# Small experts multiplied in fp32 straight from the loaded weight block, in four column tiles of 32 tokens

## The chip, the cores and the metric

The kernel runs on one core of a Trainium2 chip. The metric is the device time of one execution in microseconds (us). Before the change three runs gave 1251.96, 1253.52 and 1254.34 us, median 1253.52.

## What is computed

A trunk of two encoder layers on 256 tokens of 1024 channels, everything in float32. Each layer is a token mixer (three groups of attention heads) and a channel mixer, each followed by a layer norm. The channel mixer of layer 0 is a dense SwiGLU, that of layer 1 is a mixture of 8 experts, of which each token takes the best two:

```python
def swiglu(x, w_gate, w_up, w_down):
    return (jax.nn.silu(x @ w_gate) * (x @ w_up)) @ w_down

def moe_swiglu(x, w_router, w_gate, w_up, w_down):
    logits = (x @ w_router).astype(jnp.float32)
    top_v, top_i = lax.top_k(logits, TOP_K)
    gates = jax.nn.softmax(top_v, axis=-1)
    combine = jnp.sum(jax.nn.one_hot(top_i, N_EXPERTS, dtype=jnp.float32) * gates[..., None], axis=-2)
    out = jnp.zeros_like(x)
    for e in range(N_EXPERTS):
        out = out + combine[..., e:e + 1].astype(x.dtype) * swiglu(x, w_gate[e], w_up[e], w_down[e])
    return out
```

An expert's inner width is 3584. With the given inputs the eight experts get 2, 0, 235, 0, 18, 1, 0 and 256 tokens.

## The kernel before

**Blocks.** All weights pass through the core in blocks of 1 MB (`UNIT` = 2048 floats on each of 128 partitions). The sync queue loads block n into slot n mod 6 of `raw` (`load`). An expert has 42 blocks: for each of 7 chunks of 512 inner columns two of gate and two of up (each half of the 1024 input channels), then 14 of down (256 inner rows each).

**Splitting.** A product is made in fp32r, with each operand cut in a high part (rounded to fp32r) and a low part (the rest). ScalarE makes `w_hi` from `raw` (`split_hi`, L672), VectorE `w_lo` = `raw` - `w_hi` (`split_lo`, L945), each in 3 slots. `split_hi` of block n waits until TensorE has used block n-3 (`unit_used`); the slot of `raw` is free for block n+6 when `w_lo` of block n is made (`lo_done`).

**Large and small experts.** An expert with more than 64 tokens (`SMALL`) is large: all 256 tokens go through it, as two tiles of 128, with three products for each piece (`column_units` and `row_units`: lines 1485, 1486 and 1543 or 1571), 24 matmuls of 128 x 512 a block. An expert with 1 to 64 tokens is small: its tokens are gathered by a product with a selection matrix (`gather`, L1866), and since they are at most 64, their high and low parts stand side by side in one stationary tile of 128 columns (`xs`, `hs`). A block then takes 8 matmuls, four with `w_hi` and four with `w_lo` (`small_columns` L1902, `small_rows` L1915). The upper 64 partitions of the result (from the low parts) are copied by ScalarE (L843) and added to the lower 64 by VectorE (L1326, L1332), which also multiplies silu(gate) by up (L1336); the product is transposed on TensorE in four tiles (`small_transposes`, L1888), split again (L854, L1343), and the outputs go back to the tokens through `scatter` (L1924), two fp32r matmuls for each of four quarters.

**The order.** Two large and three small experts make one `TRIO`; `interleaved(2, 3)` writes out the order of its 84 large and 126 small blocks by hand. Behind each large block come one or two small ones where the small are due. Counted from that list, the small blocks stand in 72 stretches between large ones, 54 of two blocks and 18 of one; the densest runs are five or six times "two small, one large"; four large blocks end the list. The engines all follow this list. Each engine is in order, and semaphores carry the dependences.

Of the kernel before, what the change touches and what calls it, by code (L numbers as in the profile page):

```python
# [39 lines left out]
SMALL = P // 2  # L40
MAX_LARGE = TOP * SEQ // (SMALL + 1)
# [84 lines left out]
assert all(u % NR == 0 and u % NH == 0 for u in (U_TRIO, U_PAIR, U_REST)) and F_DENSE % CW == 256  # L126
# [50 lines left out]
def encoder(nc, x, w_in, w_out, beta_mix, diff_lambda, diff_norm_g, na_rpb, ln1_g, ln1_b, ln2_g, ln2_b,  # L177
            ffn_w_gate, ffn_w_up, ffn_w_down, moe_w_router, moe_w_gate, moe_w_up, moe_w_down, table, out):
    ctx = ExitStack()
    with ctx:  # L180
# [58 lines left out]
        with ExitStack() as s:  # L239
            hT_hi = sb("hT_hi", [P, F_EXP // P, SEQ], F32R, scope=s)  # L240
            hT_lo = sb("hT_lo", [P, F_EXP // P, SEQ], F32R, scope=s)
            xs = sb("xs", [P, KT, P], F32R, scope=s)
            hs = sb("hs", [P, NF, P], F32R, scope=s)
            hid_s = sb("hid_s", [P, 2, CW], scope=s)
            sel = sb("sel", [P, NT, P], scope=s)
            selT = sb("selT", [P, NT, P], F32R, scope=s)
# [100 lines left out]
        sel_ready = sem("sel_ready")  # L347
        s_gate = sem("s_gate")
        s_up = sem("s_up")
        s_half = sem("s_half")  # L350
        s_silu = sem("s_silu")
        s_hid = sem("s_hid")
        s_psum = sem("s_psum")
        s_hi = sem("s_hi")
        s_lo = sem("s_lo")
        gather_psum = sem("gather_psum")
        g_hi = sem("g_hi")
        g_lo = sem("g_lo")
        selT_psum = sem("selT_psum")
        selT_in = sem("selT_in")  # L360
        y_hi = sem("y_hi")
        y_lo = sem("y_lo")
# [6 lines left out]
        yo_hi = hs[:, NF // 2 - 2:NF // 2 + 6, :].rearrange("p k t -> p (k t)")  # L369
        yo_lo = hs[:, NF // 2 + 6:NF, :].rearrange("p k t -> p (k t)")  # L370

        def small_out(units):

            return 2 if units is REST else 6

# [113 lines left out]
        def _(sp):  # L489
# [3 lines left out]
            def load(n, src, off=0):  # L493

                if n >= NR:
                    sp.wait_ge(lo_done, n - NR + 1 + off)
                k = src.shape[1]
                sp.dma_start(raw[:, n % NR, :].rearrange("p (k n) -> p k n", k=k), src).then_inc(raw_in[n % NR], 16)
# [27 lines left out]
            def expert_block(n, e, kind, c, part, off=0):  # L526
# [6 lines left out]
                load(n, src.rearrange("o (k p) n -> p (o k) n", p=P), off)  # L533

            def expert_loads(units, e_large, e_small, off, again=None):

                experts = {}
                for u, (who, i, kind, c, part) in enumerate(units):
                    if (who, i) not in experts:
                        at = sp.snap(e_large + i if who == "L" else e_small + i)  # L540
                        experts[who, i] = sp.value_load(work[0:1, bass.ds(at, 1)], min_val=0, max_val=NE - 1)
                        if u == 0:
                            first_at = at
                            if again is not None:
                                with sp.If(again > 0):
                                    for v, (_, _, *block) in enumerate(units[0:FIRST_UNITS]):
                                        expert_block(BASE_MOE + v, experts[who, i], *block, off)
                    if again is not None and (who, i, kind, c) == (*units[0][0:2], "down", 0):
                        experts[who, i] = sp.value_load(work[0:1, bass.ds(first_at, 1)], min_val=0, max_val=NE - 1)
                    if u >= FIRST_UNITS:  # L550
                        expert_block(BASE_MOE + u, experts[who, i], kind, c, part, off)
# [11 lines left out]
            with sp.If(n_trio > 0):  # L563
                with sp.Fori(0, n_trio) as r:
                    expert_loads(TRIO, r, sp.snap(n_large + r), 0)
            with sp.If(n_pair > 0):
                with sp.Fori(0, n_pair) as r:
                    expert_loads(PAIR, sp.snap(n_trio * 2 + r), sp.snap(n_large + n_trio * 3 + r),
                                 sp.snap(n_trio * U_TRIO + r * U_PAIR), sp.snap(n_trio + r))
            with sp.If(n_rest > 0):  # L570
                with sp.Fori(0, n_rest) as i:
                    expert_loads(REST, 0, sp.snap(n_large + n_trio * 3 + n_pair + i),
                                 sp.snap(n_trio * U_TRIO + n_pair * U_PAIR + i * U_REST), sp.snap(n_trio + n_pair + i))
            sp.wait_ge(lo_done, sp.snap(n_trio * U_TRIO + n_pair * U_PAIR + n_rest * U_REST + (BASE_MOE - NR + 1)))
# [89 lines left out]
        def _(act):  # L664
            act.dma_start(tab[:, 0:P], table[:, 0:P]).then_inc(ident_in, 16)

            def split_hi(n, off=0, use=0):

                act.wait_ge(raw_in[n % NR], 16 * (n // NR + 1) + use)
                if n >= NH:  # L670
                    act.wait_ge(unit_used, n - NH + 1 + off)
# [155 lines left out]
            for n in range(NH):  # L827
                split_hi(BASE_MOE + n)

            def gathered(item):  # L830

                act.wait_ge(gather_psum, item + 1)
                nc.scalar.activation(xs[:, :, 0:SMALL], bank[:, 5, :].rearrange("p (k j) -> p k j", j=SMALL),
                                     ACT.Copy).then_inc(g_hi, 1)

            def small_half(c, kind, cs, used):

                act.wait_ge(unit_used, used)
                if kind == "up":
                    act.wait_ge(s_gate, cs + (c + 1))  # L840
                elif c > 1:
                    act.wait_ge(s_up, cs + (c - 1))
                nc.scalar.activation(hid_s[SMALL:P, c % 2, :], bank[SMALL:P, 6 if kind == "gate" else 7, :],  # L843
# [7 lines left out]
            def small_hidden_hi(c, cs):  # L851

                act.wait_ge(s_psum, cs + (c + 1))
                nc.scalar.activation(hs[:, 4 * c:4 * c + 4, 0:SMALL],  # L854
                                     bank[:, 5, 0:4 * SMALL].rearrange("p (k j) -> p k j", j=SMALL),
                                     ACT.Copy).then_inc(s_hi, 1)
# [15 lines left out]
            def outputs_hi(units, used):  # L872

                act.wait_ge(unit_used, used)
                for ch in range(2):
                    nc.scalar.activation(yo_hi[:, ch * CW:(ch + 1) * CW], bank[:, small_out(units) + ch, :], ACT.Copy).then_inc(y_hi, 1)

            def run_units(units, off, use, large, small, more):

                fix = act.snap if units is not TRIO else int  # L880
                n_units = len(units)
# [3 lines left out]
                for u, (who, i, kind, c, part) in enumerate(units):  # L885
# [13 lines left out]
                    if (who, kind, c) == ("S", "down", N_DOWN - 1):  # L899
                        outputs_hi(units, off + (n + 1))  # L900
                    if u + NH < n_units:
                        split_hi(n + NH, off, use)
                    else:
                        with act.If(more):
                            split_hi(n + NH, off, use)
# [4 lines left out]
                    if who == "S" and (kind, part) == ("up", 0) and c > 0:  # L910
                        small_hidden_hi(c - 1, cs)
                    if (who, kind, c) == ("S", "down", 0):
                        small_hidden_hi(NCH - 1, cs)
# [4 lines left out]
            with act.If(n_trio > 0):  # L918
                with act.Fori(0, n_trio) as r:
                    run_units(TRIO, 0, 0, 0, 0, n_pair + n_rest > 0)  # L920
            with act.If(n_pair > 0):
                with act.Fori(0, n_pair) as r:
                    run_units(PAIR, act.snap(n_trio * U_TRIO + r * U_PAIR), act.snap(n_trio * use_trio + r * use_pair),
                              act.snap(n_trio * 2 + r), act.snap(n_trio * 3 + r), r + 1 < act.snap(n_pair + n_rest))
            with act.If(n_rest > 0):
                with act.Fori(0, n_rest) as i:
                    run_units(REST, act.snap(n_trio * U_TRIO + n_pair * U_PAIR + i * U_REST),
                              act.snap(n_trio * use_trio + n_pair * use_pair + i * use_rest),
                              0, act.snap(n_trio * 3 + n_pair + i), i + 1 < n_rest)
# [3 lines left out]
        def _(dve):  # L933
# [376 lines left out]
            def gathered(item):  # L1310

                dve.wait_ge(g_hi, item + 1)
                nc.vector.tensor_tensor(xs[:, :, SMALL:P], bank[:, 5, :].rearrange("p (k j) -> p k j", j=SMALL),
                                        xs[:, :, 0:SMALL].bitcast(F32), ALU.subtract).then_inc(g_lo, 1)
# [6 lines left out]
            def small_gate(c, cs):  # L1321

                if c > 1:
                    dve.wait_ge(s_psum, cs + (c - 1))
                dve.wait_ge(s_half, cs * 2 + (2 * c + 1))
                nc.vector.tensor_tensor(hid_s[0:SMALL, c % 2, :], bank[0:SMALL, 6, :], hid_s[SMALL:P, c % 2, :],  # L1326
                                        ALU.add).then_inc(s_gate, 1)

            def small_up(c, cs):

                dve.wait_ge(s_half, cs * 2 + (2 * c + 2))
                nc.vector.tensor_tensor(bank[0:SMALL, 7, :], bank[0:SMALL, 7, :], hid_s[SMALL:P, c % 2, :],  # L1332
                                        ALU.add).then_inc(s_up, 1)
                dve.wait_ge(s_up, cs + (c + 1))
                dve.wait_ge(s_silu, cs + (c + 1))
                nc.vector.tensor_tensor(hid_s[0:SMALL, c % 2, :], hid_s[0:SMALL, c % 2, :], bank[0:SMALL, 7, :],  # L1336
                                        ALU.mult).then_inc(s_hid, 1)

            def small_hidden_lo(c, cs):

                dve.wait_ge(s_hi, cs + (c + 1))
                at = slice(4 * c, 4 * c + 4)
                nc.vector.tensor_tensor(hs[:, at, SMALL:P], bank[:, 5, 0:4 * SMALL].rearrange("p (k j) -> p k j", j=SMALL),  # L1343
                                        hs[:, at, 0:SMALL].bitcast(F32), ALU.subtract).then_inc(s_lo, 1)
# [8 lines left out]

            def outputs_lo(units, item):

                for ch in range(2):
                    dve.wait_ge(y_hi, item * 2 + (ch + 1))
                    nc.vector.tensor_tensor(yo_lo[:, ch * CW:(ch + 1) * CW], bank[:, small_out(units) + ch, :],
                                            yo_hi[:, ch * CW:(ch + 1) * CW].bitcast(F32), ALU.subtract).then_inc(y_lo, 1)
# [26 lines left out]
            def run_units(units, off, large, small, done, more):  # L1386
# [4 lines left out]
                gathers = gathers_behind(units)  # L1391
                if -1 in gathers:
                    gathered(fix(small + gathers[-1]))

                def add_outputs(u):

                    which = {}
                    for at, (v, who, i, q) in enumerate(adds):
# [6 lines left out]
                        same = [a[3] for a in adds[0:at]]  # L1405
# [6 lines left out]
                for u, (who, i, kind, c, part) in enumerate(units):  # L1412
# [12 lines left out]
                    if (who, kind, c) == ("S", "down", N_DOWN - 1):  # L1425
                        outputs_lo(units, fix(small + i))
                    if u + NH < n_units:
                        split_lo(BASE_MOE + u + NH, off)
                    else:
                        with dve.If(more):  # L1430
                            split_lo(BASE_MOE + u + NH, off)
# [4 lines left out]
                    if who == "S" and (kind, part) == ("up", 0) and c > 0:  # L1436
                        small_hidden_lo(c - 1, cs)
# [616 lines left out]
```

## Time and profile before

| | |
|---|---|
| median of three runs | 1253.52 us |
| profiled execution | 1252.83 us |
| its span, first to last instruction | 1250.5 us |
| TensorE (PE) busy | 1197.7 us, 96% |
| PE weight loads (PEld) | 982.4 us, 79% |
| VectorE (DVE) | 903.3 us, 72% |
| ScalarE (ACT) | 705.9 us, 56% |
| mean granted TensorE clock | 0.985 |
| bytes moved | 300.09 MB, 240 GB/s over the span |

### The profile page before, as it was taken

Reading aid. Unit: us, or ns where it says so; the run is one execution under the profiler, and the core shown is the slowest. Engines: PE = TensorE matmul, PEld = TensorE weight load, DVE = VectorE, ACT = ScalarE, POOL = GpSimd, SP = SyncE. Lnnn points to the kernel's source line nnn. Section 1 sums busy time; section 2 is a strip of 40 time slices with the busy share of each in tenths; the row PEclk is TensorE's granted clock in tenths of the full one; section 3 lists DMA queues with packets and bytes.
Section 4 is the critical chain, followed back from the end, with each engine's and each line's share of the span. In section 5 each row is a group of like instructions: output and inputs, shape, how many; then the busy total and the mean of one; then the engine's idle time right before and its main releaser. Section 6 shows DMA issues by size and latency. Waiting matters only on the chain.

```text
span 1250.5 us, 14906 instructions
## 1 busy us (share of the span) xinstructions
PE 1197.7 (96%) x5824; PEld 982.4 (79%) x5824; DVE 903.3 (72%) x844; ACT 705.9 (56%) x722; POOL 46.0 (4%) x45
## 2 busy tenths in 40 slices
PE   7999999999999995899999999999999999999995
PEld 6778778888777784788888888888888888887884
DVE  4886745553668757588888778878876798887675
ACT  4566444443346550667676556676765576766550
POOL 3000200000130000000000000000000000000000
PEclk9999999999999996899999999999999999999998
DMA  9933375655575001989988888998988899887960
GB/s 302 333 119 102 101 225 172 200 175 172 167 211 185 1 1 31 341 303 334 310 303 296 302 308 273 338 326 293 332 301 314 273 317 322 297 308 285 345 244 37
DMA packets 126785, 300.09 MB, mean 240 GB/s; under 512 B 4938, under 2 KB 7128, under 8 KB 126704
## 3 DMA queue, kind: packets, MB, share of 16 engines
q1 hardware_dynamic: 124304, 291.52, 67.2%
q0 software_dynamic: 2112, 6.87, 2.2%
q8 instruction: 50, 0.82, 0.3%
q10 hardware_dynamic: 288, 0.63, 0.1%
q14 instruction: 31, 0.25, 0.1%
HBM read 297.88 MB, written 1.12 MB: 239 GB/s over the span
## 4 chain that ended last, share of the span: by engine, by line
PE 88%; DVE 4%; DMA 3%; ACT 2%; POOL 2%; issue 2%; SPq 0%; POOLq 0%; DVEq 0%; ACTq 0%
PE bank L1485 20%; PE bank L1486 20%; PE bank L1902 12%; PE bank L1543 11%; PE bank L1915 6%; PE bank L1571 5%; DMA raw<-in_w_in 3%; PE bank L1650 2%; PE bank L1759 2%; PE bank L1744 1%; ACT w_hi L672 1%; DVE w_lo L945 1%; PE bank L1882 1%; POOL rstd L633 1%; PE bank L1866 1%
## 5 line engine op out<-in xcount | busy, mean ns | idle before, releaser
L945 DVE TENSOR_TENSOR w_lo<-raw,w_hi 128x2048 fp32r<-128x2048 f32 x273 | 620.0, 2288 | 248.8 <-ACT w_hi L672 247.6
L672 ACT ACTIVATE w_hi<-raw 128x2048 fp32r<-128x2048 f32 x275 | 521.8, 1916 | 272.9 <-PE bank L1543 138.9
L1485 PE MATMUL bank<-w_hi,xT_hi 128*128 128x512 f32 (+1 forms) x832 | 327.0, 394 | 18.4 <-ACT w_hi L672 12.2
L1486 PE MATMUL bank<-w_hi,xT_lo 128*128 128x512 f32 (+1 forms) x832 | 321.7, 388 | 0.0
L1485 PEld LDWEIGHTS bank<-w_hi,xT_hi 128*128 128x128 f32 x832 | 157.4, 189 | 50.8 <-issue 16.6
L1486 PEld LDWEIGHTS bank<-w_hi,xT_lo 128*128 128x128 f32 x832 | 157.6, 189 | 30.2
L1543 PE MATMUL bank<-w_lo,xT_hi 128*128 128x512 f32 (+1 forms) x640 | 168.3, 386 | 0.0
L1543 PEld LDWEIGHTS bank<-w_lo,xT_hi 128*128 128x128 f32 x640 | 117.9, 188 | 25.8 <-DVE w_lo L945 2.3
L1485 PE MATMUL bank<-w_hi,hT_hi 128*128 128x512 f32 x312 | 122.0, 391 | 2.0 <-issue 2.0
L1486 PE MATMUL bank<-w_hi,hT_lo 128*128 128x512 f32 x312 | 121.5, 389 | 0.0
L1902 PE MATMUL bank<-w_hi,xs 128*128 128x512 f32 x336 | 93.0, 398 | 0.0
L1902 PE MATMUL bank<-w_lo,xs 128*128 128x512 f32 x336 | 90.1, 390 | 0.0
L1571 PE MATMUL bank<-w_lo,hT_hi 128*128 128x512 f32 x312 | 83.4, 389 | 0.0
L1902 PEld LDWEIGHTS bank<-w_lo,xs 128*128 128x128 f32 x336 | 63.1, 188 | 13.6
L1902 PEld LDWEIGHTS bank<-w_hi,xs 128*128 128x128 f32 x336 | 61.0, 188 | 12.1
L1485 PEld LDWEIGHTS bank<-w_hi,hT_hi 128*128 128x128 f32 x312 | 58.6, 188 | 14.7 <-issue 2.6
L1571 PEld LDWEIGHTS bank<-w_lo,hT_hi 128*128 128x128 f32 x312 | 58.6, 188 | 12.2
L1486 PEld LDWEIGHTS bank<-w_hi,hT_lo 128*128 128x128 f32 x312 | 58.6, 188 | 12.0
L1650 PE MATMUL bank<-w_lo,xT_hi 128*128 128x512 f32 x192 | 52.3, 395 | 0.0
L633 POOL TENSOR_TENSOR rstd<-var_eps,tab 128x1 f32<-128x1 f32 x8 | 12.2, 1524 | 1061.1 <-DVE var_eps L1103 1061.1
L1915 PE MATMUL bank<-w_hi,hs 128*128 128x512 f32 x168 | 46.3, 398 | 0.0
L1915 PE MATMUL bank<-w_lo,hs 128*128 128x512 f32 x168 | 45.0, 390 | 0.0
(203 smaller groups left out, 1081.0 us busy)
## 6 DMA issues: line engine op xcount, KB each, us to landing
raw<-in_moe_w_gate SPq DMA_DIRECT2D x70, 1024.0 KB, 5.5
raw<-in_moe_w_up SPq DMA_DIRECT2D x70, 1024.0 KB, 5.6
raw<-in_moe_w_down SPq DMA_DIRECT2D x70, 1024.0 KB, 5.4
raw<-in_w_in SPq DMA_DIRECT2D x24, 1024.0 KB, 9.4
raw<-in_ffn_w_gate SPq DMA_DIRECT2D x11, 1024.0 KB, 5.1
raw<-in_ffn_w_up SPq DMA_DIRECT2D x11, 1024.0 KB, 5.2
raw<-in_ffn_w_down SPq DMA_DIRECT2D x11, 1024.0 KB, 4.9
raw<-in_w_out SPq DMA_DIRECT2D x8, 1024.0 KB, 5.5
```

Of the source, the lines that this page charges most:

```text
L633: nc.gpsimd.tensor_tensor(rstd[:, tt:tt + 1], var_eps[:, tt:tt + 1], const("minus_half")[:, 0:1], ALU.pow).then_inc(rstd_ready, 1)
L672: nc.scalar.activation(w_hi[:, n % NH, :], raw[:, n % NR, :], ACT.Copy).then_inc(hi_done, 1)
L945: nc.vector.tensor_tensor(w_lo[:, n % NH, :], raw[:, n % NR, :], w_hi[:, n % NH, :].bitcast(F32), ALU.subtract).then_inc(lo_done, 1)
L1485: nc.tensor.matmul(o, hi, wh, start=start, stop=False)
L1486: nc.tensor.matmul(o, lo, wh, start=False, stop=False)
L1543: ins = nc.tensor.matmul(o, xh[:, kt, t], wl[:, k, :], start=False, stop=kt == KT - 1)
L1571: ins = nc.tensor.matmul(bank[:, banks[2 * tt + ch], :], xh[:, 2 * i + k, t], wl[:, 2 * k + ch, :], start=False, stop=i == last and k == 1)
L1650: ins = nc.tensor.matmul(o, xT_hi[:, kt, t], wl[:, k, :], start=False, stop=kt == KT - 1)
L1744: ins = nc.tensor.transpose(bank[:, 4, j * P:(j + 1) * P], prob[:, ga % 2, i, kt * P:(kt + 1) * P], ident)
L1759: ins = nc.tensor.matmul(bank[:, 5, col:col + HD], probT[:, ga % 2, i * NT + kt, :], proj[:, kt, v0 + h * HD:v0 + (h + 1) * HD], start=(kt ...
L1902: ins = nc.tensor.matmul(bank[:, b, :], xs[:, kt, :], wv[:, k, :], start=kt == 0 and ready is None, stop=kt == KT - 1 and ready is not None)
L1915: ins = nc.tensor.matmul(bank[:, b0 + ch, :], hs[:, 2 * i + k, :], wv[:, 2 * k + ch, :], start=i == 0 and k == 0 and ready is None, stop=i ...
```

## The change

`SMALL` goes from 64 to 32. With the given token counts the same experts are large and small, so the same `TRIO` order runs. For a small expert's blocks the splits are left out on ScalarE and VectorE; TensorE waits for the load itself and reads `raw` as fp32. The four 128-row pieces of a block go to four column tiles of the array: piece k multiplies 32 stationary columns (the gathered tokens' channels of that piece) and writes partitions 32k to 32k+31 of one PSUM bank. The four partial sums are added afterwards: ScalarE copies the upper 64 partitions as before, VectorE adds them to the lower 64 and then adds the two halves of 32 (one add more for gate and one for up in each chunk). In the down blocks the four tiles are two channel halves by two row pieces; `scatter` adds the two row pieces itself, by a selection matrix that holds the tokens four times, in one fp32 matmul over 64 partitions for each quarter. `xs`, `hs`, `yo` and `selT` are plain fp32 now, and their low parts are gone. Only large blocks pass through `w_hi` and `w_lo`, whose three slots they now have alone. A slot of `raw` that held a small block is free when TensorE has used it (`unit_used`), one that held a large block when `w_lo` is made, as before.

```diff
-SMALL = P // 2
+SMALL = P // 4
...
+                def free(u):
+
+                    v = u - NR
+                    if v >= 0 and units[v][0] == "L":
+                        return lo_done, BASE_MOE + ahead[v] + 1 + off_l
+                    if v >= 0 or again is not None:
+                        return unit_used, BASE_MOE + v + 1 + off
+                    return lo_done, BASE_MOE + v + 1
...
+            def large_split(at, o, off, use):
+
+                n, m = BASE_MOE + at[o], BASE_MOE + o
+                act.wait_ge(raw_in[n % NR], 16 * (n // NR + 1) + use)
+                if o >= NH:
+                    act.wait_ge(unit_used, BASE_MOE + at[o - NH] + 1 + off)
...
-                nc.vector.tensor_tensor(hid_s[0:SMALL, c % 2, :], bank[0:SMALL, 6, :], hid_s[SMALL:P, c % 2, :],
-                                        ALU.add).then_inc(s_gate, 1)
+                h = hid_s[:, c % 2, :]
+                nc.vector.tensor_tensor(h[0:P // 2], bank[0:P // 2, 6, :], h[P // 2:P], ALU.add).then_inc(s_gate_pair, 1)
+                dve.wait_ge(s_gate_pair, cs + (c + 1))
+                nc.vector.tensor_tensor(h[0:SMALL], h[0:SMALL], h[SMALL:2 * SMALL], ALU.add).then_inc(s_gate, 1)
...
-                    if u + NH < n_units:
-                        split_lo(BASE_MOE + u + NH, off)
-                    else:
-                        with dve.If(more):
-                            split_lo(BASE_MOE + u + NH, off)
+                    if u in at[0:-NH]:
+                        large_split(at, at.index(u) + NH, off, off_l)
...
+            def small_block(n, use):
+
+                pe.wait_ge(raw_in[n % NR], 16 * (n // NR + 1) + use)
+                return raw[:, n % NR, :].rearrange("p (k n) -> p k n", k=4)
+
+            def small_columns(n, part, b, use):
+
+                w = small_block(n, use)
+                for k in range(4):
+                    ins = nc.tensor.matmul(bank[k * SMALL:(k + 1) * SMALL, b, :], xs[:, part * 4 + k, :], w[:, k, :],
+                                           start=part == 0, stop=part == 1)
                 ins.then_inc(unit_used, 1)
...
+            def small_rows(n, i, b, use):
+
+                w = small_block(n, use)
+                for ch in range(2):
+                    for k in range(2):
+                        g = 2 * ch + k
+                        ins = nc.tensor.matmul(bank[g * SMALL:(g + 1) * SMALL, b, :], hs[:, 2 * i + k, :], w[:, 2 * k + ch, :],
+                                               start=i == 0, stop=i == N_DOWN - 1)
                 ins.then_inc(unit_used, 1)
...
                 tt, ch = q // 2, q % 2
-                for y, stop in ((yo_hi, False), (yo_lo, True)):
-                    ins = nc.tensor.matmul(bank[:, SCATTER_BANKS[q], :], selT[:, tt, :], y[:, ch * CW:(ch + 1) * CW],
-                                           start=not stop, stop=stop)
-                ins.then_inc(scatter_psum, 1)
...
+                half = slice(ch * 2 * SMALL, (ch + 1) * 2 * SMALL)
+                nc.tensor.matmul(bank[:, SCATTER_BANKS[q], :], selT[half, tt, :], yo[half, :],
+                                 start=True, stop=True).then_inc(scatter_psum, 1)
```

## Rows read from the trace of the kernel before

**Rows 1.** Busy time by stretch: window, length, engines (instructions), PEclk, DMA share, GB/s.

```profile
0.00:500.00 500.00, 464.81 (x2478) 382.43 (x2478) 317.56 (x442) 230.58 (x361) 42.98 (x43) 0.98 0.48 156
500.00:1237.00 737.00, 732.94 (x3346) 600.00 (x3346) 576.51 (x389) 475.29 (x361) 0.00 (x0) 0.99 0.85 300
1237.00:1250.50 13.50, 0.00 (x0) 0.00 (x0) 9.25 (x14) 0.00 (x0) 3.02 (x2) 0.66 0.22 83
```

**Rows 2.** Waits between 500 and 1240 us: who waited for whom, us, times, longest.

```profile
DVE w_lo L945 <- ACT w_hi L672: 142.6, 81, 5.3
ACT w_hi L672 <- PE bank L1543: 92.3, 38, 5.0
ACT w_hi L672 <- PE bank L1571: 72.0, 25, 5.7
...
PE bank L1485 <- ACT w_hi L672: 9.4, 1, 9.4
...
PEld bank L1543 <- DVE w_lo L945: 2.3, 8, 0.4
```

**Rows 3.** The chain that ended last, 500 to 1250 us: start, us, instructions.

```profile
525.47 3.63 PE bank L1902 x16
...
580.80 2.04 PE bank L1902 x8
```

**Rows 4.** The same stage by line and form: xcount, busy us, mean ns, idle before.

```profile
L945 DVE TENSOR_TENSOR w_lo<-raw,w_hi 128x2048 fp32r<-128x2048 f32 x206 | 466.6, 2287 | 139.0 <-ACT w_hi L672 138.2
L672 ACT ACTIVATE w_hi<-raw 128x2048 fp32r<-128x2048 f32 x205 | 387.7, 1916 | 169.0 <-PE bank L1543 92.3 <-PE bank L1571 72.0 <-PE bank L1915 3.0
...
L843 ACT ACTIVATE hid_s<-bank 64x512 f32<-64x512 f32 x42 | 25.0, 595 | 1.2
...
L1326 DVE TENSOR_TENSOR hid_s<-bank,hid_s 64x512 f32<-64x512 f32 x21 | 14.3, 683 | 0.7
...
L1924 PE MATMUL bank<-hs,selT 128*128 128x512 f32 x24 | 6.8, 407 | 0.0
```

**Rows 5.** TensorE in order of time, into and out of a tile mode (start, us).

```profile
102.91 0.84 PE L1650 MATMUL bank<-w_lo,xT_hi 128*128 128x512 f32 x3
103.68 0.39 PE L1490 MATMUL bank<-qk_hi 64*128 64x256 f32 x2
103.91 0.29 PE L1491 MATMUL bank<-qk_lo,qk_hi 64*128 64x256 f32 x2
104.02 0.28 PE L1492 MATMUL bank<-qk_hi,qk_lo 64*128 64x256 f32 x2
...
555.65 0.46 PE L1888 MATMUL bank<-tab,hid_s 64*128 64x64 f32 x4
556.03 0.50 PE L1485 MATMUL bank<-w_hi,xT_hi 128*128 128x512 f32 x1
```

**Rows 6.** Single instructions by line: duration ns min/median/max, first and last start.

```profile
L1866 PEld LDWEIGHTS bank<-sel,xtok x32: 187/192/192, 516.0 to 519.6; 128*128 128x128 f32 x32
L1866 PE MATMUL bank<-sel,xtok x32: 217/275/275, 516.3 to 519.7; 128*128 128x64 f32 x32
...
L1888 PE MATMUL bank<-tab,hid_s x84: 221/223/272, 555.6 to 1151.2; 64*128 64x64 f32 x84
...
L1882 PE MATMUL bank<-tab,row x112: 270/272/273, 543.7 to 1143.5; 128*128 128x128 f32 x112
...
L1902 PE MATMUL bank<-w_lo,xs x336: 387/389/398, 526.2 to 1137.5; 128*128 128x512 f32 x168
```

**Rows 7.** Busy time in stretches of 10 us, columns as in Rows 1.

```profile
500.00:510.00 10.00, 6.63 (x21) 5.34 (x22) 5.96 (x5) 5.74 (x3) 0.00 (x0) 0.63 1.05 391
...
570.00:580.00 10.00, 10.00 (x47) 8.28 (x46) 8.35 (x6) 6.85 (x5) 0.00 (x0) 1.00 1.01 349
...
1210.00:1220.00 10.00, 10.00 (x46) 8.28 (x45) 6.86 (x5) 5.85 (x5) 0.00 (x0) 1.00 0.33 106
```

**Rows 8.** DMA issues: line, queue, xcount, KB each, median us from issue to landing.

```profile
raw<-in_moe_w_gate SPq DMA_DIRECT2D x70, 1024.0 KB, 5.5
```

More of the change, by code:

```diff
@@ L125 @@
            for units in (TRIO, PAIR, REST))
-assert all(u % NR == 0 and u % NH == 0 for u in (U_TRIO, U_PAIR, U_REST)) and F_DENSE % CW == 256
+LARGE_AT = {name: [u for u, unit in enumerate(units) if unit[0] == "L"]
+            for name, units in (("trio", TRIO), ("pair", PAIR), ("rest", REST))}
+L_TRIO, L_PAIR = len(LARGE_AT["trio"]), len(LARGE_AT["pair"])
+assert all(u % NR == 0 for u in (U_TRIO, U_PAIR, U_REST)) and L_TRIO % NH == 0 and L_PAIR % NH == 0 and F_DENSE % CW == 256
 TABLE = {}
@@ L366, in encoder, with large_before @@
         out_done = sem("out_done")
[L369 to L370 removed]
         def small_out(units):
             return 2 if units is REST else 6
+        def large_before(units):
+            return [sum(1 for unit in units[0:u] if unit[0] == "L") for u in range(len(units))]
         def scatter_units(units, i):
@@ L870, in large_hidden_hi, with small_outputs, run_units @@
                                      bank[:, 4, :].rearrange("p (k t) -> p k t", t=P), ACT.Copy).then_inc(e_hi, 1)
-            def outputs_hi(units, used):
+            def small_outputs(units, used):
                 act.wait_ge(unit_used, used)
-                for ch in range(2):
-                    nc.scalar.activation(yo_hi[:, ch * CW:(ch + 1) * CW], bank[:, small_out(units) + ch, :], ACT.Copy).then_inc(y_hi, 1)
-            def run_units(units, off, use, large, small, more):
+                nc.scalar.activation(yo[:], bank[:, small_out(units), :], ACT.Copy).then_inc(y_in, 1)
+            def run_units(units, at, off, use, large, small):
                 fix = act.snap if units is not TRIO else int
-                n_units = len(units)
+                for o in range(min(NH, len(at))):
+                    large_split(at, o, off, use)
                 gathers = gathers_behind(units)
@@ L1384, in add_small, with run_units @@
                 add_output(k, q, bank[:, SCATTER_BANKS[q], :])
-            def run_units(units, off, large, small, done, more):
+            def run_units(units, at, off, off_l, large, small, done):
                 fix = dve.snap if units is not TRIO else int
@@ L1390, in run_units @@
                 adds = additions(units)
-                gathers = gathers_behind(units)
-                if -1 in gathers:
-                    gathered(fix(small + gathers[-1]))
+                for o in range(min(NH, len(at))):
+                    large_split(at, o, off, off_l)
                 def add_outputs(u):
                     which = {}
-                    for at, (v, who, i, q) in enumerate(adds):
+                    for k, (v, who, i, q) in enumerate(adds):
                         if v != u:
@@ L1404, in add_outputs @@
                                                            max_val=DUMMY if who == "S" else NE - 1)
-                        same = [a[3] for a in adds[0:at]]
+                        same = [a[3] for a in adds[0:k]]
                         dve.wait_ge(added, done + (len(same) - same[::-1].index(q) if q in same else 0))
@@ L1890, in small_transposes @@
                 ins.then_inc(s_psum, 1)
-            def small_columns(n, part, b, off):
-                nk = KT // 2
-                pe.wait_ge(hi_done, off + (n + 1))
-                for w, ready in ((w_hi, None), (w_lo, lo_done)):
-                    if ready is not None:
-                        pe.wait_ge(lo_done, off + (n + 1))
-                    wv = w[:, n % NH, :].rearrange("p (k n) -> p k n", k=nk)
-                    for k in range(nk):
-                        kt = part * nk + k
-                        ins = nc.tensor.matmul(bank[:, b, :], xs[:, kt, :], wv[:, k, :],
-                                               start=kt == 0 and ready is None, stop=kt == KT - 1 and ready is not None)
-                ins.then_inc(unit_used, 1)
@@ L1938, in bank5_read @@
                     if made["small"]:
-                        pe.wait_ge(s_lo, fix(small * NCH + made["small"]))
+                        pe.wait_ge(s_in, fix(small * NCH + made["small"]))
                     if made["sel"]:
@@ L1942, in bank5_read @@
                     if made["gather"]:
-                        pe.wait_ge(g_lo, fix(small + made["gather"]))
+                        pe.wait_ge(g_in, fix(small + made["gather"]))
                     pe.wait_ge(added, done + made["adds"])
```

205 lines of the change are left out of this document (92 added, 113 removed).

## The prediction

> **What bounds the kernel now.** I read the busy time by stretch first, to find the stage that the change touches. The experts take the stretch from 500 to 1237 us, and there TensorE is busy for 732.94 of 737 us at a granted clock of 0.99; the 500 us before hold none of the changed code, the 13.5 us behind are the last norm and the store [rows 1]. Then the waits of the stage: ScalarE's splits wait for TensorE (164 us together), VectorE's for ScalarE (142.6 us), and TensorE waits for a split 9.4 us once, at the start, and 2.3 us in eight small pieces [rows 2]. So the splits are not late anywhere; they lie under TensorE's work. Last the chain: it runs through TensorE, and shows the small blocks by themselves, 16 matmuls (two blocks) in 3.63 us, 8 in 2.04 us where the row includes a step out of something else [rows 3]. That is 0.227 us a matmul. What TensorE does is what the stage costs; 126 fewer splits on the two other engines are worth nothing by themselves.
>
> **What is removed.** 126 small blocks at 8 matmuls of 0.227 us: 1008 x 0.2269 = 228.7 us of TensorE [rows 3]. Further 126 splits of 1.916 us on ScalarE and of 2.287 us on VectorE [rows 4], 241 and 288 us, all hidden today.
>
> **What takes its place, the duration of one record.** A block takes 4 matmuls in plain fp32, each two records. The trace has no fp32 matmul with 512 columns. From below: a record costs as an fp32r one, 0.227 us. From above: the gather's records move 64 columns and start (519.7 - 516.3)/31 = 0.110 us apart [rows 6], so 512 columns cost at most 8 x 0.110 = 0.88 us. Between them: transposes in fp32 take 221 ns with 64 columns and 272 ns with 128, that is 0.80 ns a column [rows 6], where fp32r goes at 227/512 = 0.44. This is nearly two passes, and the gather's shortest record (217 ns, the one that waits for no weights) lies by the 64-column transpose. I take two passes: 0.453 us a record, 0.907 us for the two of a matmul.
>
> **Do the four column tiles run side by side?** From below none do: 4 x 0.907 = 3.63 us a block, twice of today's 1.81. From above all do: 0.907 us a block. No row shows column tiles. The nearest rows are the attention scores, on two row tiles (64 rows each) of the array. There the code issues all three matmuls of one head (L1490, L1491, L1492) and then the three of the other, yet the trace shows L1490 twice, then L1491 twice, then L1492 twice, and the pairs of 256 columns are 0.11 us apart [rows 5], the time of one. So two tiles run side by side at full rate, and the array takes the second tile's work ahead of the first tile's rest. What differs here is that four different pieces of 512 columns stream in at once, where the row tiles read half the partitions each. I take full overlap, 126 x 0.907 = 114.3 us.
>
> The Trainium skill, "TensorE: Matmul & The Clock Gate", section "Part 3: Packing small matmuls", states that matmuls start and end strictly in program order. The scores' rows do not agree with this: records of both tiles alternate where the code has them one tile after the other. By that rule the change would come out slower (the first rival); by the rows it gains. The same section gives a measured speedup of 2.38 for three column tiles of 32 with 512 columns; scaled to four (3.17) a block would be an estimated 1.14 us and the sum below 30 us higher.
>
> **Changing the tile mode.** The row tiles' first pair ends 0.32 us after the last 128 x 128 matmul (103.75 to 104.07) where a later pair takes 0.11; the first L1485 after the small transposes ends 0.42 us behind them (556.11 to 556.53), where 0.227 is usual [rows 5]. So 0.2 us in and 0.2 us out. The small blocks stand in 72 stretches: 72 x 0.40 = 28.8 us. Below it could be near nothing where the entry's weight loads run ahead, above 0.6 us: 43 us. The 21 small transposes are an excursion today and stay one (from column into row tiles), at nothing more; gathers keep their count and their 128-column weight loads, which set their pace.
>
> **Scatter.** 24 matmuls of 0.227 us become 12 of 0.907 us, and in six places the mode changes to 64 rows: -5.4 + 10.9 + 2.4 = +7.9 us.
>
> **The rest, at nothing, and the cover.** VectorE adds two more times per chunk, 42 x 0.683 us = 29 us [rows 4], against 288 us of splits that go. The chain behind a chunk's last up block is a copy of 0.60 us, three VectorE operations of 0.68 us and at worst one split of 2.29 us ahead of them: 4.9 us. TensorE needs the result at the next chunk's up block; between them lie two small gate blocks and at least one large block, 1.8 + 24 x 0.227 = 7.3 us. Covered, by 2.4 us even then; without it, some 2 us in 21 places. The large blocks have the three split slots alone, so ScalarE may split three large blocks ahead: with more lead than now. If TensorE never waited for small splits before, nothing is gained there either.
>
> **The sync queue.** A load behind a small block now waits for TensorE to use that block, where before it waited for a split made up to three blocks earlier. Queued behind this load are all later ones. But the load is for the sixth block on, and a load lands 5.5 us after its issue [rows 8]; five blocks of TensorE work are at least 15 us. What is late next is the bandwidth. 210 blocks of 1.049 MB are 220.2 MB; over 737 - 77 = 660 us that is 334 GB/s, against 300 now. The queue reached 391 GB/s with empty slots, and 349 in a full stretch [rows 7], so at 349 to 391 the transfers take 563 to 631 us, less than 660. Within a dense run (two small, one large: 1.81 + 5.44 + 0.40 = 7.65 us) 411 GB/s would be needed. At 360 GB/s six such groups are 52.4 us of transfer for 45.9 us of TensorE; six slots hold back most of the 6.5 us. I add 5 us for all of these runs, 0 to 30 as its ends.
>
> **Sum**, on the profiled execution's 1252.83 us: -228.7 + 114.3 + 28.8 + 7.9 + 5 = -72.7, so 1180 us. The median of the runs is 0.7 us above that execution, which I leave out.
>
> **Rivals.**
> (a) *Tiles overlap only by two* (or the streams get half the rate, or a record takes 0.88 us): the two records of one tile must run one after the other, and if the next tile may start only behind them, a block takes 4 x 0.453 = 1.81 us, as today. Nothing is gained, and mode changes and scatter cost 37 us: 1290 us. This is the case of the other sign. It decides from a block time of 228.7 - 36.7 = 192 us / 126 = 1.52 us on. For it: four streams over all 128 partitions are in no row. Against: the scores' order. Chance 0.14.
> (b) *No overlap*: 457 us for the blocks, +228 + 37: 1518 us. Chance 0.06.
> (c) *Partial overlap*, 1.15 to 1.45 us a block: +31 to +68 on the forecast, 1211 to 1248 us. Chance 0.13.
> (d) *One pass a record*: 0.453 us a block, 57 us less: the stage would need 600 us of TensorE and 563 to 631 us of transfer, so they collide; 1130 to 1150 us. For it: nothing but that fp32r costs this; against it the transposes' slope. Chance 0.07.
> (e) *Bandwidth binds*: at 330 GB/s sustained, 667 us of transfer and some 10 us behind the last one, 1195 to 1215 us. For it: DMA shares of 1.01 already now. Chance 0.09.
> My forecast, full overlap with two passes, 1165 to 1195 us: chance 0.51.
> That the experts fall otherwise into large and small is excluded by the counts.
>
> **Range and chances.** Forecast, (c), (d) and (e) hold 0.80; (a) and (b) stay out. The range is then 1130 to 1250 us; that of the likeliest case alone is 1165 to 1195. Differences within 0.2% (2.5 us) are what the runs can't tell from no change. Faster by more: 0.78 (0.51 + 0.13 + 0.07 + 0.09, less 0.02 for the edge of (c)); same 0.02; slower 0.20.
>
> **What would show it.** In the profile after: the small blocks' records twice 504 in number, about 0.45 us apart within a tile, with four of them starting within some 0.05 us; two small blocks in 1.8 us on the chain; L1485 behind them 0.2 us late; 84 splits instead of 210; the DMA share near 1 in dense runs and TensorE's waits for `raw` at a few us. Records of a block that start one after the other, 0.45 us apart, would be (a), 0.9 us apart per matmul (b). The prediction is wrong at its root if plain fp32 streams at another rate, or the column tiles share one stream.

## The result and the profile after

The changed kernel takes 1375.64 us (median of 4 runs, 1372.67 to 1377.97) against 1252.78 us before: 1.098 times the time, 95% interval 1.096 to 1.100. It is slower by 123 us where 1180 us was forecast. The profiled execution took 1376.39 us, with a span of 1374.4.

Busy time by stretch, after, columns as in Rows 1:

```profile
0.00:500.00 500.00, 466.58 (x2478) 384.03 (x2478) 316.93 (x439) 230.23 (x361) 42.94 (x43) 0.98 0.48 155
...
500.00:1361.00 861.00, 700.43 (x3346) 452.96 (x3346) 312.96 (x280) 238.17 (x232) 0.00 (x0) 0.89 0.71 257
...
1361.00:1374.40 13.40, 0.00 (x0) 0.00 (x0) 9.21 (x14) 0.00 (x0) 3.02 (x2) 0.62 0.22 83
```

Against [rows 1] the first 500 us and the tail are as before; the expert stage grew from 737 to 861 us. Its TensorE is not the bound any more: it is busy 700 of 861 us, 161 us idle, and at a mean granted clock of 0.89. VectorE fell from 577 to 313 us and ScalarE from 475 to 238, as they should. The transfers run at 257 GB/s and a share of 0.71, less than before. No engine and no queue is full, so the engines must be waiting for each other in turn.

The waits of that stage, all engines, after:

```profile
DVE w_lo L1339 <- ACT w_hi L856: 527.7, 78, 17.7
ACT w_hi L856 <- DMA raw<-in_moe_w_gate: 168.4, 26, 15.3
ACT w_hi L856 <- DMA raw<-in_moe_w_up: 168.2, 28, 10.2
ACT w_hi L856 <- DMA raw<-in_moe_w_down: 153.7, 25, 20.1
...
PE bank L1882 <- DVE hT_lo L1385: 89.5, 14, 10.0
...
PE bank L1901 <- DVE hid_s L1353: 30.8, 7, 5.8
...
PE bank L1901 <- DVE acc L1379: 17.3, 2, 8.9
```

In [rows 2] ScalarE's splits waited for TensorE. Now 79 of the 84 wait for a load, 490 us together, and VectorE waits behind them. TensorE never waits for a load itself; it waits for small pieces of VectorE's work: the low part of a transposed tile (`hT_lo`), a sum (`hid_s`), an addition to the output (`acc`). Those pieces take 0.7 us each. The greater part of its waiting, 95.0 us, is that of the large experts' transposes. One such place in the chain that ended last, start and us:

```profile
591.01 0.99 PE bank L1901 x8
592.00 0.36 PE bank L1888 x4
592.36 1.04 PE bank L1901 x8
593.40 0.02 issue
593.42 9.14 DMA raw<-in_moe_w_up
602.56 0.02 issue
602.58 1.92 ACT w_hi L856
604.50 0.02 issue
604.52 2.29 DVE w_lo L1339
606.81 0.61 DVE hT_lo L1385
607.42 0.14 issue
607.56 1.09 PE bank L1882 x4
608.65 1.86 PE bank L1901 x8
```

This is to be read upwards from the row of the transposes (607.56). TensorE's transposes write a bank of which `hT_lo` has still to be read; in VectorE's queue `hT_lo` stands behind a split, the split waits for ScalarE's, that one for a load, and the load was issued only when TensorE had finished a small block (593.40) and with it freed the slot. The load took 9.14 us, the two splits and `hT_lo` another 5. TensorE had one large block to do, until 599.02, and then stood still for 8.54 us:

```profile
598.18 0.84 PE L1543 MATMUL bank<-w_lo,xT_hi 128*128 128x512 f32 x3
607.56 1.09 PE L1882 MATMUL bank<-tab,row 128*128 128x128 f32 x4 [8.54 <-DVE hT_lo L1385]
```

The same time on ScalarE shows a high part of a tile right behind the split, which the VectorE operation above needs:

```profile
602.58 1.91 ACT L856 ACTIVATE w_hi<-raw 128x2048 fp32r<-128x2048 f32 x1 [6.10 <-DMA raw<-in_moe_w_up]
604.51 0.60 ACT L897 ACTIVATE hT_hi<-bank 128x512 fp32r<-128x512 f32 x1
```

### The profile page after: what moved, and what is told of

Read it like the earlier page. It is cut to its first block, busy times and chain, and to the rows that moved or that the text cites. A ratio compares the mean times of both kernels' runs of the same rounds, so it can differ in the third digit from the quotient of the medians.

```text
span 1374.4 us, 14529 instructions
## 1 busy us (share of the span) xinstructions
PE 1167.0 (85%) x5824; PEld 837.0 (61%) x5824; DVE 639.1 (46%) x730; ACT 468.4 (34%) x593; POOL 46.0 (3%) x45
## 4 chain that ended last, share of the span: by engine, by line
PE 58%; DMA 19%; DVE 11%; ACT 6%; issue 3%; POOL 2%; SPq 1%; DVEq 0%; POOLq 0%; ACTq 0%
PE bank L1485 14%; PE bank L1486 13%; DMA raw<-in_moe_w_up 8%; PE bank L1543 6%; PE bank L1901 6%; DMA raw<-in_moe_w_gate 5%; ACT w_hi L856 4%; DMA raw<-in_moe_w_down 4%; DVE w_lo L1339 4%; PE bank L1571 4%; PE bank L1911 3%; PE bank L1650 2%; PE bank L1759 2%; PE bank L1882 1%; DMA raw<-in_w_in 1%
## 5 line engine op out<-in xcount | busy, mean ns | idle before, releaser
L1339 DVE TENSOR_TENSOR w_lo<-raw,w_hi 128x2048 fp32r<-128x2048 f32 x84 | 192.5, 2291 | 527.7 <-ACT w_hi L856 527.7
L1485 PE MATMUL bank<-w_hi,xT_hi 128*128 128x512 f32 (+1 forms) x832 | 341.3, 412 | 20.4 <-ACT w_hi L856 9.1
L1486 PE MATMUL bank<-w_hi,xT_lo 128*128 128x512 f32 (+1 forms) x832 | 329.3, 397 | 0.0
L856 ACT ACTIVATE w_hi<-raw 128x2048 fp32r<-128x2048 f32 x84 | 160.7, 1914 | 494.4 <-DMA raw<-in_moe_w_gate 168.4
L1485 PEld LDWEIGHTS bank<-w_hi,xT_hi 128*128 128x128 f32 x832 | 162.8, 196 | 102.2 <-issue 61.9
L970 DVE TENSOR_TENSOR w_lo<-raw,w_hi 128x2048 fp32r<-128x2048 f32 x63 | 144.2, 2290 | 107.5 <-ACT w_hi L691 107.1
L691 ACT ACTIVATE w_hi<-raw 128x2048 fp32r<-128x2048 f32 x65 | 124.6, 1918 | 101.3 <-PE bank L1543 46.6
L1901 PE MATMUL bank<-raw,xs 128*32 128x512 f32 x672 | 105.8, 727 | 53.6 <-DVE hid_s L1353 30.8
L1485 PE MATMUL bank<-w_hi,hT_hi 128*128 128x512 f32 x312 | 128.3, 411 | 6.1 <-issue 6.1
L1882 PE MATMUL bank<-tab,row 128*128 128x128 f32 x112 | 23.9, 352 | 95.0 <-DVE hT_lo L1385 89.5
L1882 PEld LDWEIGHTS bank<-tab,row 128*128 128x128 f32 x112 | 16.4, 178 | 104.1 <-issue 95.0
L1901 PEld LDWEIGHTS bank<-raw,xs 128*32 128x32 f32 x672 | 16.6, 120 | 94.0 <-issue 49.2
```

What stands on the lines that cost most here:

```text
L691: nc.scalar.activation(w_hi[:, n % NH, :], raw[:, n % NR, :], ACT.Copy).then_inc(hi_done, 1)
L856: nc.scalar.activation(w_hi[:, m % NH, :], raw[:, n % NR, :], ACT.Copy).then_inc(hi_done, 1)
L970: nc.vector.tensor_tensor(w_lo[:, n % NH, :], raw[:, n % NR, :], w_hi[:, n % NH, :].bitcast(F32), ALU.subtract).then_inc(lo_done, 1)
L1339: nc.vector.tensor_tensor(w_lo[:, m % NH, :], raw[:, (BASE_MOE + at[o]) % NR, :], w_hi[:, m % NH, :].bitcast(F32), ALU.subtract).then_inc( ...
L1485: nc.tensor.matmul(o, hi, wh, start=start, stop=False)
L1486: nc.tensor.matmul(o, lo, wh, start=False, stop=False)
```

## The experiments

**How far ahead a large block is split.** The change splits a large block when the third large block before it is in turn. In the mixed list that is 7 to 9 places ahead in 70 of 81 cases, and 6 slots hold only six. Theory A: that split stands at the head of two in-order queues and waits for a load whose slot TensorE has still to free, while what TensorE needs next stands behind it in the same two queues. Theory B: a small block's slot is simply freed too late. The edit, the same on both engines, with `LEAD` = 3 (4 to 7 in later runs; these also have one wait of VectorE on its own last addition). It keeps the rule of the third large block before as a second bound; the splits ahead of the first block, which follow the same function, are left out here:

```diff
+        def split_behind(at, o):
+
+            return max(at[o] - LEAD, at[o - NH] if o >= NH else -1)
...
-                    if u in at[0:-NH]:
-                        large_split(at, at.index(u) + NH, off, use)
+                    for o in [o for o in range(len(at)) if split_behind(at, o) == u]:
+                        large_split(at, o, off, use)
```

> The changed kernel, with one thing altered: a large block is split when the block three places before it in the list is in turn, as in the kernel before, and not when the third large block before it is (7 to 9 places ahead in 70 of 81 cases, which is beyond the six slots of raw). Theory A, the split stands at the head of ScalarE's and VectorE's queues and waits for a load whose slot TensorE frees only by work that needs those same queues: with the split within three places the stalls vanish and the time is that of TensorE's work, 1170 to 1200 us. Theory B, the loads as such come too late, since the slot of a small block is freed three blocks later than before and 6 slots are too few: little changes, 1330 to 1375 us. Theory C, the small blocks in column tiles or the lower clock are the cost: also above 1300 us.

Measured: 1175.72 us (1173.84 to 1178.12), ratio 0.937, interval 0.936 to 0.939. The loss is gone and a gain stands in its place. With so short a lead TensorE does wait for ScalarE's splits at times, 18.9 us in 10 places, where with four places it is 9.3 us once, at the start of the stage; and in the stretch of 520 to 1100 us it is idle for 12 us and not 1.

> As the run with three places, but each large block is split four places ahead where the third large block before it is done by then (and one wait of VectorE on its own last addition more). Theory A: at the split, the newest load it can wait for was released two blocks of TensorE ago, some 5 us, a little less than a load takes; 1185 to 1230 us. Theory B: no different from three places, above 1330 us.

Measured: 1160.62 us in one execution. The expectation of 1185 to 1230 us was wrong: nothing was lost by the fourth place. The same kernel again, in four executions:

> The changed kernel with the splits at most four places ahead, now timed against the kernel before. By the one look: 1158 to 1164 us, ratio 0.925 to 0.930.

Measured: 1164.26 us (1162.9 to 1165.04), ratio 0.929, interval 0.927 to 0.930.

> As the run with three places, but five places ahead. Theory A: the load that the split waits for was released only one block of TensorE ago, so each large block holds both queues for a few us; 1230 to 1320 us, between the run with four places and the changed kernel. Theory B: as with three and four places, above 1330 us.

Measured: 1161.8 us, one execution. This expectation was wrong too. ScalarE's splits wait 271 us for loads, and TensorE waits 2 us in all for what stands behind them: a split that waits does no harm as long as TensorE has work that needs neither queue.

> Splits of large blocks at most six places ahead (three, four and five gave 1175.7, 1160.6 and 1161.8 us). The load of the sixth block on needs the slot of the block that is in turn, so the split now waits for TensorE's present block and for the whole load behind it. Theory A: the queues are held for a load's time, but TensorE needs nothing more than that block of them: some tens of us slower than five places, 1170 to 1230 us. Theory B (slots and loads alone decide, not the place of the split): as with five places, 1160 us.

Measured: 1188.83 us, one execution.

> Seven places ahead: the split stands in the queues ahead of work that TensorE needs before it can free the slot for the load that the split waits for, except where the queue gets round it. The changed kernel differs only in the places where the third large block is 8 or 9 places on (52 of 81). Theory A: most of the loss is back, 1250 to 1350 us, the changed kernel being 1375. Theory B: still 1160 us.

Measured: 1229.92 us, one execution, a little below what was expected. From 5 places to 6 it costs 27 us, from 6 to 7 another 41 us, and the changed kernel's rule, with its 8 and 9, 146 us more. Four executions of one of these kernels differ by 2 to 5 us, so these steps are real, and the 1 us between four and five places is not. The same matmuls, loads and slot rules in all of them: only the place of the splits in two queues differs, and that one wait. Nothing of this is left for theory B. The stretch of 520 to 1100 us shows it, columns as in Rows 1. With at most four places (the timed run):

```profile
520.00:1100.00 580.00, 579.14 (x3069) 388.42 (x3068) 289.11 (x257) 215.67 (x218) 0.00 (x0) 0.99 0.95 351
```

With six:

```profile
520.00:1100.00 580.00, 558.32 (x2927) 372.69 (x2927) 279.37 (x254) 209.78 (x216) 0.00 (x0) 0.99 0.91 334
```

With seven:

```profile
520.00:1100.00 580.00, 540.31 (x2779) 351.99 (x2778) 263.47 (x240) 196.74 (x203) 0.00 (x0) 0.97 0.88 319
```

TensorE's idle time in these 580 us goes from 1 to 22 to 40 us, and the transfer rate falls with it, since it is TensorE that frees the slots. One idle stretch of 7.4 us stands in each of the last two kernels with no releaser named. With six places it ends at 1072.08, 0.1 us after VectorE's last product of a large chunk (`row`, 1070.70 to 1071.98), which stood behind a split there too.

**The late release by itself**, in the kernel before:

```diff
-                    sp.wait_ge(lo_done, n - NR + 1 + off)
+                    sp.wait_ge(unit_used if n >= BASE_MOE + NR else lo_done, n - NR + 1 + off)
```

> The kernel before, with one thing altered: in the expert stage a load waits until TensorE has used the block six places before it (as small blocks do after the change), and not only until that block is split. Splits stay three places ahead. Theory A: three blocks of TensorE work, about 10 us, remain for a load that lands in 5.5 us, so 1253 to 1262 us. Theory B, the late release itself starves the engines: some tens of us slower, 1280 us or more.

Measured: 1253.71 us, ratio 1.000, interval 0.999 to 1.001. With splits three places ahead, freeing every slot only on use costs nothing at 300 GB/s. The opposite, the changed kernel's far splits with slots freed early, was not tried: a small block is read from its slot, so it cannot be freed before use.

**Which queue.** ScalarE by the changed kernel's rule, VectorE at most four places ahead; against the kernel with four places, on ScalarE only (and the splits ahead of the first block again):

```diff
-                    for o in [o for o in range(len(at)) if split_behind(at, o) == u]:
-                        large_split(at, o, off, use)
+                    if u in at[0:-NH]:
+                        large_split(at, at.index(u) + NH, off, use)
```

> ScalarE splits by the rule of the changed kernel (behind the third large block before), VectorE at most four places ahead. Theory A with ScalarE's queue as the one that matters (its silu, its copies out of PSUM wait behind the split that waits for the load): the loss stays, above 1320 us, since everything VectorE needs comes through ScalarE. If it was VectorE's queue: near 1160 us.

Measured: 1392.89 us, one execution. The far split in ScalarE's queue alone is enough for a loss of the whole size (1375.64 us with both queues far). In this kernel VectorE waits for ScalarE's small work (waits of the stage):

```profile
DVE hT_lo L1391 <- ACT hT_hi L902: 291.9, 27, 17.8
...
DVE up_s L1367 <- ACT hid_s L876: 111.8, 15, 12.2
DVE hid_s L1358 <- ACT hid_s L876: 79.0, 11, 18.6
```

and TensorE for VectorE:

```profile
PE bank L1888 <- DVE hT_lo L1391: 59.4, 12, 7.9
PE bank L1549 <- DVE w_lo L1344: 45.6, 14, 7.4
...
PE bank L1577 <- DVE w_lo L1344: 13.9, 4, 6.4
```

The loss is of the same size but not in all the same places: 59.5 us are waits for VectorE's splits, which now stand behind `hT_lo`; in the changed kernel TensorE never waited for those.

Whether VectorE's far split alone would do the same is open; it was not tried.

**Do the column tiles run side by side?** The kernel with four places, all four pieces of a block sent to the first column tile, in the down blocks too (not shown). The sums of the other three tiles are left out:

```diff
-                    ins = nc.tensor.matmul(bank[k * SMALL:(k + 1) * SMALL, b, :], xs[:, part * 4 + k, :], w[:, k, :],
-                                           start=part == 0, stop=part == 1)
+                    ins = nc.tensor.matmul(bank[0:SMALL, b, :], xs[:, part * 4 + k, :], w[:, k, :],
+                                           start=part == 0 and k == 0, stop=part == 1 and k == 3)
```

> Splits at most four places ahead, and the small experts' four pieces of a block all go to the first column tile (partitions 0 to 31) one after the other, so that the same 4 fp32 matmuls a block have nothing beside them; the other three tiles' sums are left out, so the small experts' outputs are not the reference's. If the four column tiles run side by side at 0.907 us a block and one alone takes 0.453 us a record, a block goes to 8 x 0.427 to 0.453 = 3.4 to 3.6 us: 126 x 2.5 to 2.7 = 315 to 340 us more than 1160, 1475 to 1500 us. If the tiles gained little, under 1300 us.

Measured: 1482.67 us, one execution, 322 us above the first one with four tiles. On its chain two small blocks take 6.99 us:

```profile
525.48 6.98 PE bank L1907 x16
677.34 6.99 PE bank L1907 x16
```

That is 0.437 us a record and 3.49 us a block. With four tiles, TensorE in order of time, one and then two small blocks, each between large ones, and the small transposes:

```profile
617.22 1.07 PE L1549 MATMUL bank<-w_lo,xT_hi 128*128 128x512 f32 x4
618.21 1.06 PE L1907 MATMUL bank<-raw,xs 128*32 128x512 f32 x8
619.21 0.50 PE L1491 MATMUL bank<-w_hi,xT_hi 128*128 128x512 f32 x1
...
623.88 1.07 PE L1549 MATMUL bank<-w_lo,xT_hi 128*128 128x512 f32 x4
624.88 1.92 PE L1907 MATMUL bank<-raw,xs 128*32 128x512 f32 x16
626.74 0.43 PE L1894 MATMUL bank<-tab,hid_s 32*128 32x32 f32 x4
```

From the end of the large block before (618.29, 624.95) to their own end it is 0.98 us for one block and 1.85 us for two, so 0.87 us for a block and 0.11 us for going into the column tiles; the L1491 behind them ends at 619.71, 0.44 us later where 0.227 is usual: 0.21 us for coming out. Four tiles give 3.49/0.87 = 4.0 times one tile.

The order of the records shows it as well. In the block that begins at 618.21 four records start within 0.03 us, and four more between 618.65 and 618.70, though each of the code's four matmuls, one for each tile, leaves two records. If the second tile's first record had to wait for the first tile's second one, a block could not be done in the time of two records, 2 x 0.437 us.

The Trainium skill, "TensorE: Matmul & The Clock Gate", section "Part 3: Packing small matmuls", says that matmuls keep strict program order. The records of different tiles do not keep it here, and those of the scores in [rows 5] do not either. The same section gives a speedup of 2.38 for three column tiles. No run here has three; four, in a steady stream, give 4.0, where the prediction's estimate from that figure was 3.17.

**Fewer changes of the tile mode.** In the list, the small blocks in groups of four (gate, gate, up, up), placed when half a group is due:

```diff
+    group = [smalls[k:k + 4] for n in range(n_s) for k in range(42 * n, 42 * n + 42, 4)]
+    group = [[unit for unit in g if unit[1] == g[0][1]] for g in group]
...
         due = len(smalls) * (k - 1) / (len(larges) - 6)
...
+        if done + len(group[0]) / 2 < due:
+            order += group[0]
+            done += len(group.pop(0))
+            last = k
```

> As that, but the small blocks stand in the list in 33 groups of mostly four (gate, gate, up, up of one chunk), where they stood in 72 stretches of one or two. 39 changes into column tiles and back fewer, at 0.2 to 0.4 us each: 8 to 16 us less of TensorE. If TensorE is the bound, 1145 to 1153 us. If the transfers are the bound by now (355 GB/s at a DMA share of 0.95), nothing is gained or, as four small blocks in a row free four slots at once, some us are lost: 1158 to 1180 us.

Measured: 1164.25 us (1161.77 to 1167.91), ratio 0.928, interval 0.925 to 0.930: no different from 72 stretches. In 520 to 1100 us:

```profile
520.00:1100.00 580.00, 570.04 (x3056) 390.99 (x3056) 287.84 (x256) 215.47 (x218) 0.00 (x0) 0.99 0.94 348
```

TensorE's busy time in the whole stage fell by 8 us (642 to 634), the low end of what was expected, and its idle time rose by 12 (6 to 18). The profiled execution was the slowest of the four, 1167.91 us, so that a part of the 12 us is its own. TensorE waits 17.6 us for splits there, where with four places it is 9.3 us. The share stays at 0.94 to 0.95: the transfers are about as full as TensorE, which fits that the gain was lost to them. That is argued and not shown, as no run took the transfers away.

## Why the prediction was wrong

**The step that failed** is "so ScalarE may split three large blocks ahead: with more lead than now", together with the step on the sync queue that "five blocks of TensorE work are at least 15 us". The lead was taken as a gain, counted in large blocks. Counted in places it is 7 to 9, beyond the six slots, so the split waits for a load that is not even issued yet. What stands behind it was named only for a small chunk's last sums, with "at worst one split of 2.29 us ahead of them": the split was priced by its own work, and its wait was put at nothing. The large experts' transposes, which account for 95.0 of TensorE's 161 idle us, were not named. What the runs show is a wait of VectorE's splits of 527.7 us in 78 places, up to 17.7 us each. The five blocks of TensorE work do not run while the load is under way, because what comes after one large block stands behind the split. The sum of 15 us was too high besides: with the prediction's own block times it is 9.1 us for "two small, one large, two small" and 13.6 us for three small and two large. Nor did a load take 5.5 us: the median is 6.9 to 7.7 us in the changed kernel, though 7.4 to 8.4 us with four places, where it does no harm.

**A second part is the clock.** Three stretches of 10 us, after:

```profile
590.00:600.00 10.00, 9.02 (x51) 5.65 (x49) 3.92 (x4) 3.13 (x3) 0.00 (x0) 1.00 0.86 306
600.00:610.00 10.00, 2.44 (x12) 0.92 (x12) 4.93 (x5) 4.35 (x6) 0.00 (x0) 0.65 0.23 88
610.00:620.00 10.00, 10.00 (x49) 6.46 (x46) 0.00 (x0) 1.46 (x1) 0.00 (x0) 0.83 0.66 214
```

TensorE sat idle for 8.5 us from 599.02 on. In shorter windows of the same trace the granted clock is 1.00 up to 602 (the full level, 2.4 GHz), 0.77 from 602 to 604, 0.50 from there to 613 (half of it, 1.2 GHz) and 1.00 again from 614 on, so the work after the gap began at half. The small block behind that gap takes 1.86 us on the chain above, the one at 591.01 took 0.99. For the same 3346 matmul records the stage shows 700 us busy in the changed kernel and 642 us with four places, so this part is about 58 us. A second way gives the same: over windows of 1 us, busy time times what the granted clock lacks of 1 adds up to 62 us in the changed kernel and 6 us with four places, 56 us apart. Idle and clock together, 155 and 58 us, are the 213 us between the two stages (861 and 648 us). That the gaps bring the low clock is argued from the profiles; no run held the clock and left the gaps.

**Side by side, two passes:** right. A record takes 0.437 us (0.453 forecast), 1.9 times the 0.227 us of an fp32r record, and a block 0.87 us (0.907). Rivals (a), (b), (c) and (d), all about the array, are out. That the time landed between (a) and (b) has another cause than theirs.

**Tile modes:** right in kind, 0.32 us an excursion where 0.40 was taken: 23 us and not 28.8.

**Scatter:** three quarters, six records, take 1.91 us on the chain (1.91 us at each of its three places), where six records one after the other would take 6 x 0.437 = 2.62 us. So quarters on different halves of the array overlap; this was not foreseen.

```profile
726.96 1.91 PE bank L1925 x6
...
929.51 1.91 PE bank L1925 x6
```

With the fourth quarter, some 0.9 us, it is 3 x 2.8 = 8.4 us for 5.4 before, +3 us and, with its mode changes, about +5 where 7.9 was taken.

**The sum, corrected:** -228.7 + 126 x 0.87 + 72 x 0.32 + 5 = -91 us, 1162 us; here the last 5 us are the scatter's, and the prediction's 5 us for the bandwidth are left out. TensorE's busy time in the stage says the same by itself: 732.94 us before, 641.96 us with four places, 91.0 us less. With the splits at most four places ahead 1164.26 us is measured. The forecast's terms for TensorE came to -77.7 us, 13 us short of that; they belong to a kernel in which the queues keep TensorE fed.

**The splits' cover and the bandwidth:** that the two more additions are hidden held (VectorE 50% busy). The rate of 349 to 391 GB/s taken for a full queue held too: 351 GB/s at a share of 0.95. So rival (e) is near: it cost nothing visible with four places, and may be what took the gain of the groups of four. That last point is open.

**The Trainium skill** ("TensorE: Matmul & The Clock Gate", section "Architectural detail", on engine queue depths) says that ScalarE and VectorE take their instructions strictly in order. The trace agrees: `hT_hi` starts 0.02 us after the split that had waited 6.10 us, though what it needs was done at 591 us. The prediction weighed the page's rule on TensorE's order and did not apply this one to the moved instruction.

## What to carry to other kernels

Count the lead of a prefetching instruction in places of the list that the buffers go round in, not in those of its own kind; if it reaches beyond the ring, it waits for a load that can't start before another engine's later work. The lead of three places was a little short here and six too long. When an instruction is moved ahead in an in-order queue, write down what then stands behind it and who needs that before the wait can end. And when an edit leaves idle gaps on TensorE, expect to pay in its clock too: here 58 us on top of 155 us of gaps.

## What was not expected of the hardware

Plain fp32 with 32 stationary columns in four tiles streams four different operands of 512 columns at no loss: 0.87 us for what one tile does in 3.49 us. Direct fp32 in column tiles takes less than half the TensorE time of the fp32r split for these small experts (0.87 against 1.81 us a block, 1.05 with the changes of the tile mode), and it needs no splits. And ScalarE's queue may wait for loads 271 us in all (the kernel with five places) at no visible cost (1161.8 us), as TensorE needs next to nothing of it in that time.
